# Two mixers and an expert layer on one core: work regrouped at four seams between phases

**Trace summary.** One profiled execution on the slowest core, in us unless ns is written; L12 is line 12 of the kernel. 1 busy time (PEld: TensorE's weight loads), 2 busy tenths in 40 slices (PEclk: granted clock), 3 DMA queues, 4 the chain that ended last, 5 costly groups with the idle time before them and its releaser, 6 DMA issues. The chain is left out here.

```text
span 2894.7 us, 38658 instructions
## 1 busy us (share of the span) xinstructions
PE 2777.7 (96%) x14178; PEld 2407.4 (83%) x14178; DVE 1827.8 (63%) x3297; ACT 1226.1 (42%) x2185; POOL 735.2 (25%) x486
## 2 busy tenths in 40 slices
PE   7999999999999999998999999899999989999998
PEld 5789678799999999997888888788778768888887
DVE  5435643479979998567787888645935554444442
ACT  4434642333237777233333333367436643222222
POOL 0013310024323343455232332044343430000000
PEclk9999999999999999999999999999999989999999
DMA  3202212444457999999999999577375341222231
GB/s 132 87 33 73 68 64 96 160 153 138 123 174 263 361 344 343 340 392 359 351 361 352 361 361 352 189 213 228 132 219 146 99 156 52 102 101 101 87 113 69
DMA packets 273357, 568.13 MB, mean 196 GB/s; under 512 B 46049, under 2 KB 162657, under 8 KB 263617
## 3 DMA queue, kind: packets, MB, share of 16 engines
q1 hardware_dynamic: 232960, 422.11, 43.1%
q0 software_dynamic: 36864, 134.23, 11.9%
q10 hardware_dynamic: 3392, 9.96, 1.0%
HBM read 482.18 MB, written 84.02 MB: 196 GB/s over the span
## 5 line engine op out<-in xcount | busy, mean ns | idle before, releaser
L44 PE MATMUL gla_to_pe_ps<-hh,pe_uh 128*128 128x384 f32 x1024 | 349.3, 341 | 10.5 <-issue 7.2
L46 PE MATMUL gla_to_pe_ps<-hh,pe_ul 128*128 128x384 f32 x1024 | 343.7, 336 | 0.0
L45 PE MATMUL gla_to_pe_ps<-hl,pe_uh 128*128 128x384 f32 x1024 | 343.5, 335 | 0.0
L44 PE MATMUL gla_to_pe_ps<-pe_vh,pe_whi 128*128 128x512 f32 x768 | 300.1, 391 | 7.3 <-DVE pe_vl L1874 7.3
L45 PE MATMUL gla_to_pe_ps<-pe_vl,pe_whi 128*128 128x512 f32 x768 | 299.8, 390 | 0.0
L46 PE MATMUL gla_to_pe_ps<-pe_vh,pe_wlo 128*128 128x512 f32 x768 | 299.6, 390 | 0.0
L1699 POOL DMA_INDIRECT pe_gu<-in_u_rows,pe_urow x128 | 198.1, 1548 | 275.0 <-DVE pe_gu L1835 262.9
L1709 POOL DMA_INDIRECT pe_gv<-in_v_w,pe_vrow x128 | 159.1, 1243 | 332.1 <-DVE pe_acc L1844 307.7
L44 PEld LDWEIGHTS gla_to_pe_ps<-hh,pe_uh 128*128 128x128 f32 x1024 | 193.5, 189 | 12.4 <-issue 11.7
L1642 ACT ACTIVATE pe_whi<-pe_hw 128x768 fp32r<-128x768 f32 x64 | 54.2, 847 | 337.9 <-PE gla_to_pe_ps L46 290.4
L45 PEld LDWEIGHTS gla_to_pe_ps<-hl,pe_uh 128*128 128x128 f32 x1024 | 193.7, 189 | 0.3
(11 more groups left out here) (605 smaller groups left out, 6842.3 us busy)
## 6 DMA issues: line engine op xcount, KB each, us to landing
pe_first_u<-in_u_w SPq DMA_DIRECT2D x128, 512.0 KB, 6.1
pe_v_raw<-in_v_w SPq DMA_DIRECT2D x128, 512.0 KB, 8.1
hidden_scratch<-pe_hs SPq DMA_DIRECT2D x64, 384.0 KB, 7.1
gate_scratch<-pe_stage SPq DMA_DIRECT2D x48, 512.0 KB, 10.4
pe_hw<-hidden_scratch SPq DMA_DIRECT2D x64, 384.0 KB, 4.8
pe_gate<-gate_scratch SPq DMA_DIRECT2D x64, 384.0 KB, 5.6
gf_raw<-in_gdn_w SPq DMA_DIRECT2D x16, 1024.0 KB, 6.9
sc_first_raw<-in_sc_w SPq DMA_DIRECT2D x16, 1024.0 KB, 4.9
```

The lines of the kernel that those rows point to most:

```text
L44: pe.matmul(out, lh, rh, start=start, stop=False)
L45: pe.matmul(out, lh, rl, start=False, stop=False)
L46: return pe.matmul(out, ll, rh, start=False, stop=stop)
```

**Old kernel.**

| | before |
|---|---|
| measured time, median of 3 | 2892.72 us |
| time of the profiled execution | 2896.44 us |
| its span | 2894.7 us |
| TensorE matmul busy (PE) | 2777.7 us, 96% |
| VectorE busy (DVE) | 1827.8 us, 63% |
| ScalarE busy (ACT) | 1226.1 us, 42% |
| GpSimd busy (POOL) | 735.2 us, 25% |
| mean granted clock | 0.988 |

**Reference program.**

```python
def first_block(x, ...):
    h = rmsnorm(x, norm_mix_g[l])
    proj = h @ w_in[l]
    gq, gk, gv, gr, glr, sq, sk, sv, gate_a, gate_b = jnp.split(proj, IN_SPLIT_POINTS, axis=-1)
    log_a = jax.nn.log_sigmoid((glr @ w_gk2[l] + b_gk[l]).astype(jnp.float32)) / GLA_GATE_NORM
    o_a = gla_chunked(gq, gk, gv, log_a)                      # 4 heads, chunks of 64
    ...
    o_b = swa_sink_attention(q, k, sv, attn_sinks[l])         # 16 heads, 4 key heads, window 128
    merged = jax.nn.sigmoid(gate_a) * y_a + jax.nn.sigmoid(gate_b) * y_b
    x = x + merged @ w_out[l]
    x = x + peer_layer(rmsnorm(x, norm_ffn_g[l]), ...)        # 16384 experts

def gated_deltanet_mixer(h, w_in, conv_w, a_log, dt_bias, norm_w, w_out):
    proj = h @ w_in
    qkv, z, b_logit, a_logit = jnp.split(proj, ...)
    qkv = jax.nn.silu(causal_depthwise_conv(qkv, conv_w))
    ...
    o = chunked_gated_delta_rule(q, k, v, g, beta)            # 16 value heads, chunks of 64
    gate = jax.nn.silu(z)
    o = rms_norm(o, norm_w) * gate
    return o.reshape(bsz, t, GDN_V) @ w_out
```

**Modification.**

- First norm: all squares and roots come before the copies of the high parts; the root's table is asked for on a column of ones; the weights of the linear attention are fetched in two pieces after the third tile of x; their first high part and the gate rates of the first half of the tokens move into the norm's block. `rates_up` goes between two steps of the first q projection.
- Attention's entry: mask and sinks are fetched, and the first steps of the second gate group are done, in the block of the heads; the third gate group has a bank of its own; fewer gate steps are left per unit.
- Delta front: for the value heads ScalarE makes the high part of the next weights ahead of the first tap instead of behind; GpSimd's low part waits for the first tap; four steps of the third projection go ahead of a transpose.
- Last head: ScalarE scales the last head instead of VectorE; GpSimd splits a second piece of output weights at the end of the delta back, and `lead_in_both` does two steps of the output projection there instead of one.

```diff
+class AheadBoth(AheadTwo):
+
+    def __init__(self, nc, tag, below, shape, src, src1, at1, lasting, at_hi, at_lo):
+        super().__init__(nc, tag, below, shape, src, src1, at1, lasting)
+        self.wh1 = nc.alloc_sbuf_tensor_at(f"{tag}_first_wh1", shape, F32R, offset=at_hi)
+        self.wl1 = nc.alloc_sbuf_tensor_at(f"{tag}_first_wl1", shape, F32R, offset=at_lo)
...
+    def rates(self, pe, ps, hh, hl, half):
+        at = slice(half * 2 * P, (half + 1) * 2 * P)
+        for k in range(KD):
+            last = mm3(pe, ps[:, 2, at], (self.gh[:, k, :], self.gl[:, k, :]), (hh[:, k, at], hl[:, k, at]), k == 0, k == KD - 1)
+        last.then_inc(self.glr_mm, 1)
...
+    def steps(self, pe, ps, hh, hl, f, ks):
+        wh, wl = ((self.wh, self.wl), (self.wh1, self.wl1))[f]
+        for k in ks:
+            last = mm3(pe, ps[:, SWA_GATE, :], (wh[:, k, :], wl[:, k, :]), (hh[:, k, :], hl[:, k, :]), k == 0, k == KD - 1)
+        return last
...
-                for n in range(0, NT, 2):
-                    sp.dma_start(x[:, n, :], x_dram[rows(n), :]).then_inc(x_in[n], 16)
+                sp.dma_start(x[:, 0, :], x_dram[rows(0), :]).then_inc(x_in[0], 16)
                 sp.dma_start(ident[:], ident_dram).then_inc(ident_in, 16)
+                sp.dma_start(x[:, 2, :], x_dram[rows(2), :]).then_inc(x_in[2], 16)
                 sp.dma_start(first.glr[:], first.glr_dram).then_inc(first.glr_in, 16)
-                sp.dma_start(first.raw[:], first.w_dram).then_inc(first.raw_in, 16)
+                sp.wait_ge(x_in[2], 16)
+                for cols, landed in ((slice(0, 2 * GLA_DK), first.raw_in), (slice(2 * GLA_DK, GLA_COLS), first.vr_in)):
+                    sp.dma_start(first.raw[:, :, cols], first.w_dram[:, :, cols]).then_inc(landed, 16)
...
                 for n in range(1, NT, 2):
                     act.dma_start(x[:, n, :], x_dram[rows(n), :]).then_inc(x_in[n], 16)
-                for n in range(NT + 2):
-                    if 1 <= n <= NT:
-                        act.wait_ge(mean_ok, n)
-                        act.activation(rt[:, n - 1:n], ms[:, n - 1:n], ACT.Sqrt).then_inc(root_ok, 1)
-                    if n < NT:
-                        act.wait_ge(x_in[n], 16)
-                        act.activation(hl[:, :, rows(n)], x[:, n, :].rearrange("p (k c) -> p k c", c=P), ACT.Square,
-                                       accum_out=ss[:, n:n + 1]).then_inc(squared, 1)
-                    if n >= 2:
-                        act.wait_ge(turned, n - 1)
-                        act.activation(hh[:, :, rows(n - 2)], by_k(n - 2), ACT.Copy).then_inc(hi_ok, 1)
+                act.wait_ge(unit_ok, 1)
+                act.activation(unit[:], unit[:], ACT.Sqrt)
+                for n in range(NT):
+                    act.wait_ge(x_in[n], 16)
+                    act.activation(hl[:, :, rows(n)], x[:, n, :].rearrange("p (k c) -> p k c", c=P), ACT.Square,
+                                   accum_out=ss[:, n:n + 1]).then_inc(squared, 1)
+                    act.wait_ge(mean_ok, n + 1)
+                    act.activation(rt[:, n:n + 1], ms[:, n:n + 1], ACT.Sqrt).then_inc(root_ok, 1)
+                act.wait_ge(first.glr_in, 16)
+                act.wait_ge(first.zeroed, 1)
+                act.activation(first.gh[:, :, 0:GLA_R], first.glr[:], ACT.Copy).then_inc(first.glr_hi, 1)
+                for n in range(NT):
+                    act.wait_ge(turned, n + 1)
+                    act.activation(hh[:, :, rows(n)], by_k(n), ACT.Copy).then_inc(hi_ok, 1)
+                act.wait_ge(first.raw_in, 16)
+                act.activation(first.wh[:, :, 0:2 * GLA_DK], first.raw[:, :, 0:2 * GLA_DK], ACT.Copy).then_inc(first.w_hi, 1)
...
-                for n in range(NT + 2):
-                    if n < NT:
-                        dve.wait_ge(squared, n + 1)
-                        dve.tensor_scalar(ms[:, n:n + 1], ss[:, n:n + 1], 1.0 / D, EPS, ALU.mult, ALU.add).then_inc(mean_ok, 1)
-                        dve.wait_ge(root_ok, n + 1)
-                        dve.reciprocal(rs[:, n:n + 1], rt[:, n:n + 1]).then_inc(rstd_ok, 1)
-                        dve.wait_ge(rstd_ok, n + 1)
-                        if n == 0:
-                            dve.wait_ge(gain_in, 16)
-                        if n >= 2:
-                            dve.wait_ge(turned, n - 1)
-                        dve.scalar_tensor_tensor(xn[n % 2][:], x[:, n, :], rs[:, n:n + 1], gain[:], ALU.mult, ALU.mult).then_inc(scaled, 1)
+                for n in range(NT):
+                    dve.wait_ge(squared, n + 1)
+                    dve.tensor_scalar(ms[:, n:n + 1], ss[:, n:n + 1], 1.0 / D, EPS, ALU.mult, ALU.add).then_inc(mean_ok, 1)
+                    dve.wait_ge(root_ok, n + 1)
+                    dve.reciprocal(rs[:, n:n + 1], rt[:, n:n + 1]).then_inc(rstd_ok, 1)
+                    dve.wait_ge(rstd_ok, n + 1)
+                    if n == 0:
+                        dve.wait_ge(gain_in, 16)
                     if n >= 2:
-                        dve.wait_ge(hi_ok, n - 1)
-                        dve.tensor_tensor(hl[:, :, rows(n - 2)], by_k(n - 2), hh[:, :, rows(n - 2)].bitcast(F32), ALU.subtract).then_inc(lo_ok, 1)
+                        dve.wait_ge(turned, n - 1)
+                    dve.scalar_tensor_tensor(xn[n % 2][:], x[:, n, :], rs[:, n:n + 1], gain[:], ALU.mult, ALU.mult).then_inc(scaled, 1)
+                for n in range(NT):
+                    dve.wait_ge(hi_ok, n + 1)
+                    dve.tensor_tensor(hl[:, :, rows(n)], by_k(n), hh[:, :, rows(n)].bitcast(F32), ALU.subtract).then_inc(lo_ok, 1)
...
+                pe.wait_ge(first.glr_lo, 1)
+                pe.wait_ge(lo_ok, 2)
+                first.rates(pe, ps, hh, hl, 0)
...
-                pe.wait_ge(glr_lo, 1)
-                for k in range(KD):
-                    last = mm3(pe, ps[:, 6, :], (gh[:, k, :], gl[:, k, :]), (hh[:, k, :], hl[:, k, :]), k == 0, k == KD - 1)
-                last.then_inc(glr_ok, 1)
-                pe.wait_ge(glr_sb, 1)
-                pe.wait_ge(small_in, 16 * 4)
-                for h in range(GLA_H):
-                    last = pe.matmul(ps[:, h, :], gk2[:, h * P:(h + 1) * P], glrT[:], start=True, stop=True)
-                last.then_inc(gk_ok, 1)
-                pe.wait_ge(gate_v, 1)
+                def rates_up():
+                    pe.wait_ge(glr_sb, 1)
+                    pe.wait_ge(gk_in, 16)
+                    for h in range(GLA_H):
+                        last = pe.matmul(ps[:, 4 + h, :], gk2[:, h * P:(h + 1) * P], glrT[:], start=True, stop=True)
+                    last.then_inc(gk_ok, 1)
+
+                first.rates(pe, ps, hh, hl, 1)
...
+                            if isinstance(h, int) and h == 0 and bank == 0 and k == 2:
+                                rates_up()
...
+                sp.dma_start(sinks[:], sinks_dram.partition_broadcast(P)).then_inc(gates.small_in, 16)
+                sp.dma_start(mask[:], mask_dram).then_inc(gates.small_in, 16)
                 sp.wait_ge(w_hi, SWA_KV)
                 sp.wait_ge(w_lo, SWA_KV)
                 for f in range(2):
                     sp.dma_start(gates.raw[f][:], gates.src[f]).then_inc(gates.w_in[f], 16)
+                for f in range(2, 4):
+                    sp.wait_ge(gates.w_lo, f - 1)
+                    sp.dma_start(gates.raw[f - 2][:], gates.src[f]).then_inc(gates.w_in[f - 2], 16)
...
+                pool.wait_ge(gates.w_hi, 2)
+                pool.tensor_tensor(gates.wl1[:], gates.raw[1][:], gates.wh1[:].bitcast(F32), ALU.subtract).then_inc(gates.w_lo, 1)
...
+                project(0, range(NT))
                 for h in heads:
-                    if h + 1 < SWA_KV:
-                        project(h + 1)
+                    if h == 0:
+                        project(1, range(NT))
+                        project(2, range(1))
+                    elif h == 1:
+                        project(2, range(1, NT))
+                    elif h == 2:
+                        project(3, range(NT))
                     else:
                         pe.wait_ge(gates.w_lo, 1)
-                        for k in range(KD):
-                            last = mm3(pe, ps[:, SWA_GATE, :], (gates.wh[:, k, :], gates.wl[:, k, :]), (hh[:, k, :], hl[:, k, :]),
-                                       k == 0, k == KD - 1)
-                        last.then_inc(gates.gate_mm, 1)
+                        gates.steps(pe, ps, hh, hl, 0, range(KD)).then_inc(gates.gate_mm, 1)
+                        pe.wait_ge(gates.w_lo, 2)
+                        pe.wait_ge(gates.gate_ok, 1)
+                        gates.steps(pe, ps, hh, hl, 1, range(1))
...
+                gates.steps(pe, ps, hh, hl, 1, range(1, KD // 2))
...
+        BANK = [SWA_GATE, SWA_GATE, TR] + [SWA_GATE] * (KD - 3)
+        SPLIT_AT = {1: 4, 3: 5, 6: 6, 9: 7}
+        KEEP_AT = {2: 3, 5: 4, 8: 5, 11: 6, 14: 7}
...
-                low(1)
                 soft(0)
+                low(2)
                 soft(1)
```

(128 more changed lines are left out.)

71 lines of the change are left out of this document (46 added, 25 removed).

**After the run.** The kernel needs nearly the same time, 0.21% more.

The changed kernel takes 2897.23 us, the median of 16 runs (2894.68 to 2903.82), against 2893.06 us for the kernel before in the same session (16 runs, 2886.64 to 2898.66). The ratio is 1.0021, interval [1.0014, 1.0028]: slower by 0.2%, some 6 us by the ratio (the two medians lie 4.2 us apart), where 16 us less was forecast. The profiled execution of the changed kernel took 2895.63 us (span 2893.8 us). The two profiled executions stand within 1 us of each other and do not show the difference between the medians: the expert layer alone, from its first products with the expert weights to the start of its last transposes, took 1259.4 us in the profile of before, 1256.6 us after and 1263.9 us in that of an experiment that leaves it alike.

What follows compares the result with a forecast made beforehand. TensorE, busy 96% of the span, was taken as the bound, so only idle stretches and low-clock matmuls at seams could shrink: 2892.7 - 8 - 6 - 1 - 1 = 2876.7 us, predicted 2877, between 2868 and 2886.

Steps and rivals of the forecast that it cites:

- The forecast for the delta front: Delta front: earlier high part cannot shorten the 6.7 us silu wait; four early steps fill a 1.9 us DMA wait; minus 1.
- strongest way to no gain: First taps 1.9 us late in six value heads (11 us), doubled split 3.4 us: 2891 us; within 0.2% chance 0.05.
- The forecast for the first norm and attention's entry: Start: q projection about 11 us earlier, 3 given back, minus 8; attention's entry: waits of 4.0 and 3.0 us covered, minus 6.
- The 3 us that were allowed for VectorE's decays coming late: Start: 3 us given back because the chain of decays behind the rates moves up less than TensorE.
- The last head: Last head's seam: later lead-in against fewer low-clock matmuls and scalings side by side; minus 1 us.
- the doubled split starts the lead-in 3.4 us later: Last head: a second split runs ahead of GpSimd's split of 1.04 + 2.36 us, so the lead-in starts 3.4 us later.
- twelve matmuls out of the low-clock stretch: Last head: twelve matmuls leave the low-clock stretch behind the 5.42 us gap; no separate size given.
- the parallel scaling: Last head: the last scaling runs beside the other; no separate size given.

**Why the prediction was wrong.**

The forecast was 2877 us and a gain of 0.55%; the kernel became 0.21% slower. By the runs of single parts, as shares of the kernel before:

| part | forecast, us | measured on the whole | in us of 2893 |
|---|---|---|---|
| first norm and attention's entry | -14 | ratio 0.9954 alone | -13 |
| delta front: new order of high and low parts | 0 (and -1 for four early projection steps) | ratio 1.0041 alone | +12 |
| last head | -1 | 1.0021 with it, 0.9995 without | +8, by the traces +2.6 to +3.5 |

The three sum, within a microsecond, to the 6 us that the ratio of 1.0021 gives; with the traces' figure for the last head they sum to 2 us, and the medians lie 4.2 us apart.

**The main cause of the outcome.** Weights are used as a high part (a rounded copy) and a low part (what it leaves out). In the value heads of the delta front the change lets GpSimd make the low part of the next weights (one subtraction of 128x2048 elements from two tensors in SBUF, 4.6 us) as soon as ScalarE's first tap (the first multiplication of the short convolution) is done. At that moment VectorE is in the middle of its elimination (it solves a triangular system in small products and subtractions of SBUF tensors, 0.2 to 0.7 us each), and in four heads one of them then took 4.9 to 5.0 us: it ended when GpSimd's instruction had. Each hold puts VectorE back by 4.3 to 4.4 us ahead of its own taps (the other six multiplications of the convolution), ScalarE's silu follows them, and TensorE waits for silu four times (12.4 us) where it waited twice (6.7 us); its granted clock over the stretch is 0.93 instead of 0.96. The stretch takes 98.6 us in place of 89.7: 5.7 us more of waiting for silu, and 3.2 us more in which TensorE is busy with the same 377 matmuls (86.24 us in place of 83.00). With this order alone in the kernel before, the kernel took 2904.1 us, ratio 1.0041 [1.0027, 1.0054]. With GpSimd's subtraction of the changed kernel made to wait for VectorE's first tap, and nothing else altered, the kernel took 2884.94 us, ratio 0.9967 [0.9953, 0.9982]: six taps, which read one operand from PSUM and one from SBUF, take 4.02 us beside GpSimd as they do alone. That one wait is worth about 0.5% (0.9967 against 1.0021).

The Trainium skill, page "SBUF — State Buffer", section "Who interferes with whom", says that VectorE and GpSimd share a pair of ports as an exclusive lock, and that a VectorE instruction with two SBUF inputs contends with a GpSimd instruction that reads SBUF, while one with at most one SBUF input does not, outside VectorE's two-port modes, which it says `tensor_scalar` can enter. By that rule the elimination must stand still once GpSimd has begun and the taps must not, and the traces agree: 4.88 us in place of 0.44 for the step, 4.02 us for the taps either way.

**The forecast for the delta front.** It said that an earlier high part of the weights cannot shorten the waits for silu (6.7 us), and put the whole seam at minus 1 us. The step that failed is this term: the order alone measured plus 12 us; it looked at ScalarE and TensorE, and not at what the change makes GpSimd do and what VectorE does at that time. One of the two waits for silu (3.28 us) was not silu's own either: in the kernel before it stood behind the one elimination step that GpSimd held for 4.95 us, and with GpSimd's wait moved it was gone. The forecast's strongest way to no gain named the right place and nearly the right size (11 us), but for the wrong reason, ScalarE's first tap 1.9 us later in six heads; that its size fits is chance. In the run with GpSimd's wait moved, the first tap is just as late, and the value heads take 87.4 us, less than before the change.

**The forecast for the first norm and attention's entry held as a sum, and partly by luck.** Minus 8 and minus 6 us were put down. By the traces TensorE is 5.5 us ahead at the end of the linear attention and 15.6 us ahead at the merge, so attention's entry gave 10 us, not 6, and the two misses cancel. The 3 us that were allowed for VectorE's decays coming late were too few: two new waits of 1.62 and 1.20 us stand there, and behind them TensorE works at a granted clock of 0.50 for 3.2 us, which costs some 1.7 us more. With these two seams alone the kernel took 2881.79 us, ratio 0.9954 [0.9941, 0.9967].

**The last head.** Here GpSimd splits a second piece of output weights, and two steps of the output projection in place of one (the lead-in) go ahead of the transposes of the last two heads. The forecast saw that the doubled split starts the lead-in 3.4 us later (the wait is 3.62 us) and expected twelve matmuls out of the low-clock stretch and the parallel scaling to outweigh it. They did not: with this seam undone in the changed kernel it took 2893.75 us, ratio 0.9995 [0.9986, 1.0005], against 1.0021. No matmul left the low clock: behind the gap ahead of the output projection, now 6.71 us in place of 5.42, the first twelve again take 5.1 us. The low clock met the lead-in as well: behind the wait of 3.62 us the granted clock is 0.53 for 3.6 us, and most of its first nine matmuls start 0.43 us apart, as at 1.2 GHz, against 0.23 us for the rest. The scaling did run side by side (both heads 2.8 us behind their factors in place of 4.5), but the transposes stood behind the slow lead-in. The output projection waits 2.1 us for its fourth piece of weights, which is needed earlier now. And GpSimd's work, longer by the second split, meets two VectorE instructions of 128x16 elements in the last heads' norm: the second piece's subtraction holds the first (1.87 us against 0.83 before the change), and the low part of a head's result, which GpSimd makes right behind it in 2.37 us, holds the other (2.29 us against 0.17), so the factors for the last scaling come 3 us later: the same cause as in the delta front, in small. With the pieces split in the other order and each waited for only by its own matmuls, the 3.62 us fell to 0.23 + 0.45 us and the kernel took 2893.28 us, ratio 1.0003 [0.9990, 1.0016], an interval that touches that of the changed kernel. How much of the difference is scaling on ScalarE was not tried by itself.

The four early steps of the third projection also belong to the change. They removed a wait of 1.86 us for a transfer, and 4.7 us then stood before the product on the squared q in the changed kernel's trace (2.0, 2.0, 3.1 and 3.2 us in four other runs with them). They were not tried alone. With them and the new order added to the changed first norm and attention's entry the ratio goes from 0.9954 to 0.9995, which is the 0.41% of the order alone, so they bring about nothing, within intervals that leave some us either way.

**What to carry to other kernels.**

When work is moved earlier on one engine, follow its consumer: ask which instruction starts by that, on which engine, and what the engine that this instruction can hold is doing at that moment. In this kernel the long GpSimd instruction with SBUF operands belonged beside VectorE work that reads PSUM, and the wait that released it had to be on VectorE's own progress, not on that of a third engine. And a weight piece that is needed later should not be waited for together with one that is needed now.
